# Two attention steps without filling, and output halves behind the last values, in the first mixers of a two-block network

## What was changed

In both first mixers, TensorE makes no output half inside the attention. The first heads' transposes move from step 6 to the place just before the last values, three `output_half(0)` stand directly behind the last values, and the fourth behind the second heads' transposes. On VectorE the first heads' norm moves from behind their last values (`final(3)`, before the scores of step 6) to behind the scores of step 7, and its low eviction and its additions to x move accordingly. ScalarE evicts the first heads after the attention and rounds two weight halves before it turns to the second heads. Nothing is computed in another way.

```diff
@@ tensor
                     if g == 3:
                         latent_values(latent["w"])
                         output_slabs()
-                    if g == 6:
-                        turn_split(oc, KD // 2)
-                        output_half(0)
-                    if g == 7:
-                        output_half(0)
...
-                          [(v1, HD, 1), (vM, HD, 1)], fill, rotated, (0, 1, 4), lambda: output_half(0))
+                          [(v1, HD, 1), (vM, HD, 1)], fill, rotated, (0, 1, 4), lambda: turn_split(oc, KD // 2))
+                for _ in range(3):
+                    output_half(0)
+                turn_split(oc, KD // 2, KD // 2)
                 output_half(0)
-                turn_split(oc, KD // 2, KD // 2)
@@ scalar
-                    if g == 6:
-                        turned_hi(KD // 2, lambda k: vec("fox_out_norm", 4 * l + k))
-                    if g == 7:
-                        split(first + STAGES + 1)
 
                 attention(fill)
-                split(first + STAGES + 3)
+                turned_hi(KD // 2, lambda k: vec("fox_out_norm", 4 * l + k))
+                split(first + STAGES + 2)
                 turned_hi(KD // 2, lambda k: vec("mla_out_norm", 4 * l + k - 4), KD // 2)
@@ vector
                     if g == 7:
-                        turned_lo(KD // 2, lambda k: vec("fox_out_norm", 4 * l + k))
-                        add_output(0)
+                        heads_out(0)
+
+                def heads_out(s):
+                    head_scales(HEADS, EPS1, 1.0)
+                    head_norm(s * WIDTH, HEADS)
+                    ve.sem_inc(xs_ready, 1)
 
                 def final(g):
                     s, t, half = STEPS[g]
                     if g == 6:
-                        add_output(1)
+                        turned_lo(KD // 2, lambda k: vec("fox_out_norm", 4 * l + k))
                     if half:
                         scaled(s, t, s * WIDTH)
                         head_squares(s * WIDTH, t, HEADS, rope_tmp.rearrange("p a b -> p (a b)"))
-                        if t == TT - 1:
-                            head_scales(HEADS, EPS1, 1.0)
-                            head_norm(s * WIDTH, HEADS)
-                            ve.sem_inc(xs_ready, 1)
+                    if g == 7:
+                        heads_out(1)
 
                 attention(final, True, between)
+                add_output(0)
+                add_output(1)
                 add_output(2)
+                turned_lo(KD // 2, lambda k: vec("mla_out_norm", 4 * l + k - 4), KD // 2)
                 add_output(3)
-                turned_lo(KD // 2, lambda k: vec("mla_out_norm", 4 * l + k - 4), KD // 2)
                 for n in range(4):
                     add_output(n, True)
```

## The computation

```python
def hybrid_mixer(xn, ...):
    proj = xn @ w_in
    fq, fk, fv, f_logit, c_q, c_kv, k_rope = jnp.split(proj, offs, axis=-1)
    ...
    fox = causal_block_attention(fq, fk, fv, log_f_cum)      # 8 heads of 64
    fox = rms_norm(fox, fox_out_norm.reshape(8, 64)).reshape(B, S, 512)
    ...
    mla = causal_block_attention(q, k, v)                    # 8 heads of 64, keys of 96
    mla = rms_norm(mla, mla_out_norm.reshape(8, 64)).reshape(B, S, 512)
    return jnp.concatenate([fox, mla], axis=-1) @ w_o        # 1024 x 1024

def first_block(x, ...):
    for l in range(2):
        h = h + hybrid_mixer(rms_norm(h, attn_norm[l]), ...)
        h = h + hierarchical_moe(rms_norm(h, ffn_norm[l]), ...)
```

## Baseline

| | before |
|---|---|
| median of three runs | 1879.26 us |
| the profiled execution's own time, and its span | 1875.93 us, 1873.5 us |
| PE, PEld busy | 1640.4 us (88%), 1368.6 us (73%) |
| DVE, ACT, POOL busy | 735.2, 681.0, 795.4 us |
| mean granted TensorE clock | 0.936 |
| chain that ended last | PE 65%; DVE 11%; PEld 8%; ACT 5%; issue 4% |
| memory traffic in slices 3 to 9 of 40 (140 to 468 us) | 190 307 421 420 420 421 141 GB/s (first of 40 is slice 0) |

### Profiler output for the unedited kernel

How to read it: one execution, slowest core, us unless ns; L and a number is a source line. 1 busy time by engine, 2 the same in 40 slices (tenths; PEclk the granted TensorE clock), 3 DMA queues, 4 the chain that set the end, 5 groups by cost and what they waited for, 6 DMA issues and landing times.

```text
span 1873.5 us, 29128 instructions
## 1 busy us (share of the span) xinstructions
PE 1640.4 (88%) x11508; PEld 1368.6 (73%) x11508; DVE 735.2 (39%) x1567; ACT 681.0 (36%) x1173; POOL 795.4 (42%) x332
## 2 busy tenths in 40 slices
PE   5987899997987999869988887989799888879896
PEld 5867655447767655439978887988599788879884
DVE  5354311116445111144863345124458533441243
ACT  2433211113442211114356533544343555335442
POOL 2512000005212000016755465878677444658784
PEclk9987899998978999989999898999899998989998
DMA  7214799993207799993533244545444332445450
GB/s 242 86 68 190 307 421 420 420 421 141 106 23 319 314 421 420 422 382 136 174 119 113 91 136 169 193 149 198 157 148 168 113 113 90 164 163 180 158 180 23
DMA packets 55926, 386.87 MB, mean 206 GB/s; under 512 B 6256, under 2 KB 7664, under 8 KB 10480
## 3 DMA queue, kind: packets, MB, share of 16 engines
q1 hardware_dynamic: 55792, 385.01, 54.4%
HBM read 383.94 MB, written 1.05 MB: 205 GB/s over the span
## 4 chain that ended last, share of the span: by engine, by line
PE 65%; DVE 11%; PEld 8%; ACT 5%; issue 4%; DVEq 4%; DMA 2%; POOL 1%; ACTq 1%; PEldq 1%; SPq 0%
PE ps_a L861 10%; PE ps_a L501 7%; PE ps_a L502 7%; PE ps_a L503 7%; PE ps_o L885 6%; PE ps_v L501 5%; PE ps_v L503 4%; PE ps_v L502 4%; PE ps_o L615 3%; PEld ps_v L501 3%; PEld ps_v L503 3%; PEld ps_v L502 2%; DVE ps_o L1853 2%; DMA slabs<-in_w_gate 2%; ACT r L1110 1%
## 5 line engine op out<-in xcount | busy, mean ns | idle before, releaser
L1997 POOL TENSOR_TENSOR w_lo<-slabs,w_hi 128x1024 fp32r<-128x1024 f32 x328 | 795.2, 2432 | 1055.0 <-ACT w_hi L1071 1053.7
L1071 ACT CAST w_hi<-slabs 128x1024 fp32r<-128x1024 f32 x328 | 341.0, 1045 | 374.4 <-PE ps_v L503 262.8
L501 PE MATMUL ps_a<-xT_hi,w_hi 128*128 128x256 f32 (+1 forms) x1360 | 391.9, 288 | 5.9 <-POOL w_lo L1997 5.9
L502 PE MATMUL ps_a<-xT_lo,w_hi 128*128 128x256 f32 (+1 forms) x1360 | 386.6, 284 | 0.0
L503 PE MATMUL ps_a<-xT_hi,w_lo 128*128 128x256 f32 (+1 forms) x1360 | 386.4, 284 | 0.0
L501 PE MATMUL ps_v<-w_hi,xT_hi 128*128 128x256 f32 (+2 forms) x768 | 255.6, 333 | 42.2 <-DVE xT_lo L1418 19.5
L501 PEld LDWEIGHTS ps_a<-xT_hi,w_hi 128*128 128x128 f32 (+1 forms) x1360 | 262.8, 193 | 10.1 <-POOL w_lo L1997 6.7
L502 PEld LDWEIGHTS ps_a<-xT_lo,w_hi 128*128 128x128 f32 (+1 forms) x1360 | 262.5, 193 | 1.5 <-issue 1.4
L503 PEld LDWEIGHTS ps_a<-xT_hi,w_lo 128*128 128x128 f32 (+1 forms) x1360 | 262.2, 193 | 0.0
L502 PE MATMUL ps_v<-w_lo,xT_hi 128*128 128x256 f32 (+2 forms) x768 | 252.7, 329 | 0.0
L503 PE MATMUL ps_v<-w_hi,xT_lo 128*128 128x256 f32 (+2 forms) x768 | 252.5, 329 | 0.0
(11 more groups left out here) (258 smaller groups left out, 2397.1 us busy)
## 6 DMA issues: line engine op xcount, KB each, us to landing
slabs<-in_weights SPq DMA_DIRECT2D x162, 1024.0 KB, 4.9
r<-in_w_gate SPq DMA_DIRECT2D x32, 1024.0 KB, 15.5
r<-in_w_up SPq DMA_DIRECT2D x32, 1024.0 KB, 16.9
slabs<-in_w_up SPq DMA_DIRECT2D x28, 1024.0 KB, 18.4
r<-in_w_down SPq DMA_DIRECT2D x28, 1024.0 KB, 18.4
slabs<-in_w_down SPq DMA_DIRECT2D x24, 1024.0 KB, 18.2
slabs<-in_w_gate SPq DMA_DIRECT2D x20, 1024.0 KB, 18.0
w_places<-in_w_gate SPq DMA_DIRECT2D x8, 1024.0 KB, 14.3
```

The source lines that it names most:

```text
L501: mm(o, w[0], y[0], start=start, stop=False, skip_group_check=True)
L502: mm(o, w[0], y[1], start=False, stop=False, skip_group_check=True)
L1071: nc.scalar.copy(w_hi[:, j % STAGES, 0:n].rearrange("p (k n) -> p k n", n=src.shape[2]), src).then_inc(hi_ready, 1)
L1997: nc.gpsimd.tensor_tensor(lo, src, hi.bitcast(F32), ALU.subtract).then_inc(lo_ready, 1)
```

## Forecast, written ahead of the run

A chain of short waits, not one engine, was taken as the bound. Gains of 3.4, 6.5 and 2 us less 2 to 3 us net some 9.5 us a mixer, 19 us in all: 1860 us, between 1852 and 1871.

## Timing with the edit

New time over old: 0.9914, so faster.

The kernel takes 1860.62 us, the median of four runs (1856.89 to 1864.85), beside 1877.95 us before (four runs, 1873.64 to 1880.0): the ratio is 0.9914, with a 95% interval of 0.9897 to 0.9931. The profiled execution took 1858.74 us, with a span of 1856.4 us; it was 1873.5 us. TensorE's busy time hardly moved (1640.4 to 1637.5 us), and its mean granted clock went from 0.936 to 0.941.

The account below looks back on a forecast made before the run.

Parts of the forecast that it names:

- The norm off the softmax: First mixers, attention step 6: moving the first heads' norm from before the softmax takes out 3.4 us per mixer.
- the bare steps: Attention steps 6 and 7 without filling: the round trip of transposes, copies and values lies bare, costing 2 to 3 us.
- The cover behind the last values: Three output halves, 8.6 us together, under the second heads' scaling and norm cover TensorE's idle 6.5 us per mixer.
- The half behind the wait at full clock: The output half after the second heads' wait no longer begins after idleness; matmuls take 0.12, not 0.21 us: 2 us.
- The experts' loads move along: Expert loads behind the mixers shift with the last values and output halves; their transfers end earlier by nearly the same.
- The feared end: Idle bare steps keep TensorE's clock low through three halves, 5.1 us each, and weights are late: 1885 us; slower, chance 0.03.

## Looking back

### Why the prediction was right, and where its terms were not

The forecast was 1860 us, between 1852 and 1871, and 1860.62 was measured. The direction and the size held, and both mixers gained, 9.4 and 7.5 us where I had 9.5 each. The terms of the sum did not hold one by one; their errors cancelled, so that the total came so close is partly luck.

**The main cause.** Halves of the output product, and the transposes of the first heads that they need, stood in attention step 6 as filling, but they had waits of their own. In the first mixer TensorE idled 1.07 us for a PSUM bank that VectorE emptied late because of the norm. It then idled 5.98 us (3.88 in the second mixer) for the eviction of the transposed heads; 4.0 of the 5.98 us passed while ScalarE was still in the exponentials of steps 6 and 7. Behind the attention's last values, where VectorE needed 7.3 us for the second heads' scaling and norm, only one half was left as work. The change puts the halves where the idle time is and the norm where nobody waits. TensorE's idle time in a stretch with the same matmuls fell by 5.3 us inside the attention and by 2.8 us behind it, and 1.3 us came from the same matmuls in less busy time: 9.4 us in the first mixer, 7.5 us in the second. With the halves moved and the norm left ahead of the softmax the kernel took 1865.99 us. With the norm moved and the halves left it took 1878.98 us against 1877.37 before, a ratio of 1.0006. So the halves' place carries two thirds of the gain by itself. The norm's place adds the rest, about 5 us by the medians; the intervals of these two kernels overlap, and the traces show it as 2.9 and 1.5 us in the two mixers. It pays only once nothing in step 6 waits for that norm. That ScalarE's late eviction made the 5.98 us is read from the trace; no kernel with the eviction ahead of the exponentials was run.

**The norm off the softmax, 3.4 us gained, and the bare steps, 2 to 3 us lost: about 1 us net.** The norm was read rightly: scores waited for it, and they were taken up 4.2 us earlier. As a gain it was worth 2.9 and 1.5 us in the two mixers. The step that failed is what the filling's departure does. I took the two halves inside the steps only for work that hid round trips, and put their own waits at nothing. The bare round trip did cost something: 1.81 us of idle time before step 6's transposes in the first mixer, 0.47 in the second. But the 1.07 and 5.98 us (3.88 in the second) in front of the filling went away with it. Measured, the attention lost 5.3 us of idle time net in the first mixer and 3.4 in the second, not 1.

**The cover behind the last values, 6.5 us a mixer.** The place was right and the size was not. TensorE's idle time there was 5.7 us before (4.48 + 1.18), and 2.8 us was left after; in the second mixer it fell by 2.3 us. So the two further halves as cover gave 2.8 and 2.3 us of idle time, not 6.5 each. The reason for the rest is a thing I did not see coming: the halves need new weights, so GpSimd now subtracts beside VectorE's norm, and VectorE's chain grew from 7.3 to 10.9 us. With these two subtractions cut to a sixteenth (the other columns of the two low parts left out) the idle time vanished, and the two mixers were 3.7 and 4.9 us shorter. With all four halves of the first heads behind the second heads' transposes, so that nothing covered the chain, the chain took 6.7 us, TensorE idled 6.78 us, and the kernel took 1869.42 us.

**The half behind the wait at full clock, 2 us.** It came only in part. TensorE still idled 2.71 us before the second heads' transposes and restarted at a mean clock of 0.71 for 5.9 us; before, it was 0.50 over 3.15 us and 0.83 over the 14.8 us behind. The same matmuls from 126 us on took 1.3 us less busy time in the first mixer and 1.8 in the second.

**The experts' loads move along.** Right: the next mixer's weights started 10.2 us earlier, and the span is 17.1 us shorter against 16.9 us gained inside the two mixers. The feared end, a low clock under the three halves and 1885 us, did not come: their window has a clock of 1.00.

### What to carry to other kernels

Filling is only filling if its inputs are ready: look at the idle time in front of the filling work itself, and if that wait comes from the same engines that the main chain needs, try the work behind the chain. Two reorderings can be worth nothing and two thirds when tried one at a time and more together, so a shift that gives nothing alone should be judged again once the wait that hid it is gone. When independent work is moved under a VectorE chain, ask what it starts on GpSimd.

### What the hardware showed that was not expected

In the kernel after, a GpSimd `tensor_tensor` of 2.4 us (the subtraction that makes a low part of weights) stretched a VectorE operation on 128x16 elements from 0.17 to between 2.27 and 2.32 us, twice in each mixer. GpSimd's timeline, the two of the first mixer and a third behind the second heads' transposes:

```profile
155.18 2.40 POOL L1995 TENSOR_TENSOR w_lo<-slabs,w_hi 128x1024 fp32r<-128x1024 f32 x1 [22.44 <-ACT w_hi L1068]
158.06 2.38 POOL L1995 TENSOR_TENSOR w_lo<-slabs,w_hi 128x1024 fp32r<-128x1024 f32 x1 [0.48 <-ACT w_hi L1068]
...
169.48 2.40 POOL L1995 TENSOR_TENSOR w_lo<-slabs,w_hi 128x1024 fp32r<-128x1024 f32 x1 [0.88 <-ACT w_hi L1068]
```

The first ends at 157.58, and the VectorE operation that starts at 155.32 ends at 157.60. Here the price is the rest of the GpSimd operation. VectorE's next operations pass until the second subtraction begins at 158.06. Where the two subtractions worked on 64 elements in each partition (0.32 us), the worst VectorE operation took 0.34 us. Not every VectorE operation is held: this addition, one of whose inputs lies in PSUM, runs inside the third subtraction and takes its usual 0.69 us:

```profile
171.17 0.69 DVE L1596 TENSOR_TENSOR x<-x,ps_v 128x512 f32<-128x512 f32 x1 [2.19 <-PE ps_v L503]
```

The kernel before had a little of this too: its operation of 1.33 us at 165.81, both inputs in SBUF, began inside a subtraction that ran from 164.19 to 166.59.

The Trainium skill, "SBUF — State Buffer", section "Who interferes with whom", says that a VectorE instruction with two SBUF inputs contends with a GpSimd instruction that reads SBUF, and that the one that comes second is blocked until the other's instruction is over. The trace agrees: the held operation has two inputs in SBUF, began 0.14 us behind GpSimd's, and ended with it.

The second is TensorE's clock after idle time. With all four halves of the first heads behind the second heads' transposes, TensorE stood 6.78 us without work, and the next 6.6 us of matmuls ran at a mean clock of 0.56, near the lower of its two levels (1.2 GHz), although TensorE was busy all the time; then it was at 1.00. One output half took about 5.0 us there and 2.88 us afterwards.
